# A hybrid decoder layer on eight cores: the transposes of the normalised tiles ahead of the input projection, by DMA in place of TensorE

**Trace summary.** One profiled execution on the slowest core, in us unless ns is written; L12 is line 12 of the kernel. 1 busy time (PEld: TensorE's weight loads), 2 busy tenths in 40 slices (PEclk: granted clock), 3 DMA queues, 4 the chain that ended last, 5 costly groups with the idle time before them and its releaser, 6 DMA issues.

```text
span 2364.1 us, 36183 instructions; the slowest of 8 cores (2343.1 to 2364.1 us)
## 1 busy us (share of the span) xinstructions
PE 2101.6 (89%) x10752; PEld 1013.3 (43%) x10960; DVE 1079.4 (46%) x2074; ACT 1053.0 (45%) x2233; POOL 144.8 (6%) x247
## 2 busy tenths in 40 slices
PE   4769887899999989999799798999899997998798
PEld 2334343444444434444344444444444443444343
DVE  4354443544455334553455335554445533444333
ACT  2443533336444455453433354443644445544312
POOL 2000000000000000000000000000000000000000
PEclk9879999999999999999899899999999999999899
DMA  9937899852335313254144822345233531324233
GB/s 209 166 97 150 172 193 201 211 200 77 121 116 196 135 54 125 99 183 147 64 147 135 243 108 99 129 141 204 82 116 116 196 126 54 108 90 162 105 130 138
DMA packets 86147, 327.73 MB, mean 139 GB/s; under 512 B 7416, under 2 KB 44680, under 8 KB 57168
## 3 DMA queue, kind: packets, MB, share of 16 engines
q0 software_dynamic: 67024, 243.62, 37.7%
q1 hardware_dynamic: 18944, 81.79, 9.7%
HBM read 317.07 MB, written 46.14 MB: 154 GB/s over the span
## 4 chain that ended last, share of the span: by engine, by line
PE 69%; DMA 9%; ACT 8%; DVE 6%; issue 6%; ACTq 0%; another core or an unknown queue 0%; SPq 0%; DVEq 0%; POOL 0%; POOLq 0%
PE pbank L796 17%; PE pbank L788 16%; PE pbank L633 8%; PE pbank L745 4%; PE pbank L752 4%; PE pbank L637 4%; PE pbank L671 4%; PE pbank L679 4%; PE pbank L780 3%; DMA sb_xt<-x 2%; ACT sb_xn L817 2%; DMA sb_wsl<-w_up 2%; PE pbank L627 1%; ACT sb_PT L860 1%; DVE sb_x L1082 1%
## 5 line engine op out<-in xcount | busy, mean ns | idle before, releaser
L788 PE MATMUL pbank<-sb_hAC,sb_wsl 128*128 128x512 bf16 (+2 forms) x2197 | 488.8, 370 | 63.9 <-DVE sb_hAC L963 48.5
L860 ACT ACTIVATE sb_PT<-pbank 128x512 bf16<-128x512 f32 (+3 forms) x640 | 328.8, 532 | 463.6 <-DVE pbank L1017 359.2
L796 PE MATMUL pbank<-sb_wsl,sb_big 128*128 128x512 bf16 x2005 | 475.9, 382 | 19.7 <-DVE sb_big L1090 8.8
L1082 DVE TENSOR_TENSOR sb_x<-pbank,sb_x 128x512 f32<-128x512 f32 x384 | 260.8, 688 | 268.5 <-PE pbank L796 182.1
L788 PEld LDWEIGHTS pbank<-sb_hAC,sb_wsl 128*128 128x128 bf16 x2240 | 212.6, 100 | 294.1 <-issue 85.4
L796 PEld LDWEIGHTS pbank<-sb_wsl,sb_big 128*128 128x128 bf16 x2048 | 199.1, 98 | 255.4 <-issue 30.0
L1090 DVE TENSOR_TENSOR sb_big<-sb_rtmp 128x512 bf16<-128x512 bf16 x256 | 108.5, 425 | 312.4 <-ACT sb_rtmp L919 311.1
L633 PE MATMUL pbank<-sb_hAC,sb_wsl 128*128 128x512 bf16 x1002 | 232.9, 386 | 13.0 <-DMA sb_wsl<-w_in 9.2
L919 ACT ACTIVATE sb_rtmp<-pbank 128x512 bf16<-128x512 f32 x256 | 151.0, 596 | 192.0 <-PE pbank L788 188.9
L679 PE MATMUL pbank<-sb_PT,sb_VA 128*128 128x512 bf16 (+3 forms) x597 | 207.4, 349 | 27.1 <-ACT sb_PT L860 26.6
L671 PE MATMUL pbank<-sb_QTx,sb_KTx 73*128 73x512 bf16 (+3 forms) x640 | 225.3, 355 | 5.3 <-ACT sb_rtmp L919 2.5
(11 more groups left out here) (127 smaller groups left out, 1868.6 us busy)
## 6 DMA issues: line engine op xcount, KB each, us to landing
sb_wsl<-wcopy POOLq DMA_DIRECT2D x196, 1024.0 KB, 5.4
wcopy<-sb_wsl SPq DMA_DIRECT2D x28, 1024.0 KB, 9.6
sb_x<-x SPq DMA_DIRECT2D x32, 512.0 KB, 10.4
out<-sb_x SPq DMA_DIRECT2D x32, 512.0 KB, 4.9
sb_xt<-x SPq DMA_DIRECT2D x28, 512.0 KB, 4.5
sb_wsl<-w_xkv POOLq DMA_DIRECT2D x8, 1024.0 KB, 12.3
sb_wsl<-w_up POOLq DMA_DIRECT2D x8, 1024.0 KB, 17.7
sb_wsl<-w_down POOLq DMA_DIRECT2D x8, 1024.0 KB, 21.0
```

The costliest lines, as they stand in the source:

```text
L788: i = e.matmul(bank[:, c0:c1], wk[:, k, cb * 128:(cb + 1) * 128], hAC[:, HC, k, c0:c1], start=k == 0, stop=k == 7)
L796: i = e.matmul(bank[:, :], big[:, k, tsl], wk[:, k, :], start=k == 0, stop=k == 7)
L860: e.activation(PT[:, j.n % 3, j.c:512], bank[:, j.c:512], AF.Exp).then_inc(S["ex.act"], 1)
L1082: e.tensor_tensor(xs, bank[:, :], xs, ALU.add).then_inc(S[j.kind + ".dve"], 1)
```

**Old kernel.**

| | before |
|---|---|
| time, median of 3 runs | 2368.85 us (2363.77 to 2463.64) |
| the profiled execution: its time, its span | 2365.66 us, 2364.1 us (cores 2343.1 to 2364.1) |
| granted clock of TensorE, by core | 0.965 to 0.972 |
| busy share: TensorE, VectorE, ScalarE, GpSimd | 89%, 46%, 45%, 6% |
| chain that ended last: TensorE, DMA, ScalarE, VectorE, issue | 69%, 9%, 8%, 6%, 6% |
| DMA queues: from GpSimd (software), from SyncE (hardware), share of 16 engines | 37.7%, 9.7% |

**Reference program.**

```python
h = rms_norm(x, norm_mix)                       # feeds the input projection
qa, ka, va, qg, kg, vg, glr, rg = split(h @ w_in)          # 3088 columns
o_a = moba_attention(qa, ka, va, rp_table)      # 8 heads of 64: own block of 256 keys and 3 chosen past ones
log_a = log_sigmoid(glr @ w_gate_up + b_gate) / 16
o_g = gla_chunked(qg, kg, vg, log_a)            # gated linear attention, 4 heads
o_g = rms_norm(o_g, g_norm) * silu(rg)
x = x + concat([o_a, o_g]) @ w_out
h = rms_norm(x, norm_xattn)
m = rms_norm(mem, norm_mem)                     # 256 memory tokens
x = x + cross_attention(h @ w_xq, m @ w_xkv) @ w_xo        # 4 heads of 256
h = rms_norm(x, norm_mlp)
x = x + square(relu(h @ w_up)) @ w_down         # 4096 hidden
return rms_norm(x, norm_final)
```

**Modification.** For the 24 tiles of groups 2 to 7, a job `normd` takes the place of `norm2`: SyncE waits for the scaled tile and for the end of the last projection that reads the old `hAC`, and issues eight transposing DMAs of 128x128 from `xn` straight into `hAC`. It stands in the list right behind `norm1`. Two filler steps later `normg` lets VectorE multiply the tile in place by the gain, once all eight transfers have landed, and the first projection waits for it. A half of `xn` is now held until its transposes (of either kind) have ended, and the two filler steps in between no longer have to be finished before the residual adds begin. The other 76 tiles keep the TensorE transposes.

```diff
--- before.py
+++ after.py
@@ -46,6 +46,8 @@
     col: int = 0
     at: int = 0
     xn: int = 0
+    slot: int = 0
+    hold: tuple = ()
 
 
 class Plan:
@@ -63,6 +65,8 @@
         self.known = {}
         self.x_loads = 0
         self.x_last = 0
+        self.xn_used = [(), ()]
+        self.norms = 0
 
     def n_of(self, kind):
         return self.count.get(kind, 0)
@@ -166,7 +170,8 @@
     ngrp = nseq * NG
 
     def norm1(src, s, g, t):
-        j = P.add("norm1", src=src, s=s, g=g, t=t)
+        n = P.n_of("norm1")
+        j = P.add("norm1", src=src, s=s, g=g, t=t, slot=n % 2, hold=P.xn_used[n % 2])
         if src in ("op", "xo"):
             j.at = P.n_of(src)
         elif src != "first":
@@ -177,7 +182,16 @@
         return j
 
     def norm2(gain, dst, t):
-        P.add("norm2", bank=P.pool(), frees=("norm2.dve",), c=gain, dst=dst, col=t * 128)
+
+        P.norms += 1
+        j = P.add("norm2", bank=P.pool(), frees=("norm2.dve",), c=gain, dst=dst, col=t * 128, slot=(P.norms - 1) % 2, at=P.norms)
+        P.xn_used[j.slot] = (("norm2.pe", j.n + 1),)
+
+    def normd(i, t):
+
+        P.norms += 1
+        j = P.add("normd", col=t * 128, slot=(P.norms - 1) % 2, at=P.norms, xn=4 * i)
+        P.xn_used[j.slot] = (("nd", 128 * (j.n + 1)),)
 
     def project_qkv(i, slot):
 
@@ -186,7 +200,7 @@
         hn = P.n_of("norm2")
         w = P.slab("w_in", 0)
         for cb in range(4):
-            P.add("qp", bank=P.pool(), frees=("qp.act", "qp.dve"), w=w, c=cb, xn=hn, **a)
+            P.add("qp", bank=P.pool(), frees=("qp.act", "qp.dve"), w=w, c=cb, xn=hn, at=P.n_of("normg"), **a)
             slot(0, 1)
             if cb == 1:
                 yield
@@ -309,9 +323,10 @@
             P.add("gf", bank=P.pool(), frees=("gf.dve",), **a[t])
             if norms:
                 norm1("x", (i + 1) // NG, (i + 1) % NG, t)
-                yield True
-                yield True
-                norm2(0, HA, t)
+                normd(i + 1, t)
+                yield False
+                yield False
+                P.add("normg", col=t * 128)
             yield False
 
     def filler(i):
@@ -540,7 +555,7 @@
                 "up.act fsq.act fln.act fr.act "
                 "const.dve t5c.dve start.dve xn.dve norm2.dve qp.dve kp.dve ks.dve gp.dve vg.dve gm.dve top.dve "
                 "gate.dve t5.dve ho.dve gq.dve gc.dve gr.dve gn.dve ge.dve gf.dve kx.dve vx.dve op.dve xv.dve xo.dve up.dve "
-                "dn.dve fin.dve "
+                "dn.dve fin.dve normg.dve nd "
                 "cst blk aug wgl mask t5in gfin xt w0 w1 w2 k0 k1 k2 out0 out1 out2 out3 x1_0 x1_1 x1_2 x1_3").split():
             S[name] = st.enter_context(nc.semaphore(name.replace(".", "_")))
 
@@ -622,13 +637,15 @@
                 if j.w >= 0:
                     e.wait_ge(S["w%d" % (j.w % 3)], 16 * (j.w // 3 + 1))
                 if j.kind == "norm2":
-                    e.wait_ge(S["xn.dve"], j.n + 1)
+                    e.wait_ge(S["xn.dve"], j.at)
                     for k in range(8):
-                        i = e.transpose(pbh[j.b][:, k * 128:(k + 1) * 128], xn[:, j.n % 2, k * 128:(k + 1) * 128], ident_b[:])
+                        i = e.transpose(pbh[j.b][:, k * 128:(k + 1) * 128], xn[:, j.slot, k * 128:(k + 1) * 128], ident_b[:])
                     i.then_inc(S["norm2.pe"], 1)
                 elif j.kind in ("qp", "kp", "gp", "rp"):
                     if j.kind == "qp":
                         e.wait_ge(S["norm2.dve"], j.xn)
+                        if j.at:
+                            e.wait_ge(S["normg.dve"], j.at)
                     for k in range(8):
                         i = e.matmul(bank[:, :], wk[:, k, j.c * 128:(j.c + 1) * 128], hAC[:, HA, k, :], start=k == 0, stop=k == 7)
                     i.then_inc(S[j.kind + ".pe"], 1)
@@ -812,9 +829,9 @@
                     else:
                         e.wait_ge(S["xt"], j.at)
                         src = xt[:, :]
-                    if j.n >= 2:
-                        e.wait_ge(S["norm2.pe"], j.n - 1)
-                    e.activation(xn[:, j.n % 2, :], src, AF.Square, accum_out=ssq).then_inc(S["ssq.act"], 1)
+                    for name, value in j.hold:
+                        e.wait_ge(S[name], value)
+                    e.activation(xn[:, j.slot, :], src, AF.Square, accum_out=ssq).then_inc(S["ssq.act"], 1)
                     e.wait_ge(S["ssq.act"], j.n + 1)
                     e.activation(lnv, ssq, AF.Ln, bias=EPS, scale=1.0 / D).then_inc(S["lnv.act"], 1)
                     e.wait_ge(S["lnv.act"], j.n + 1)
@@ -957,11 +974,15 @@
                     src = xt[:, :] if j.src in ("x", "mem") else x1[:, j.t, :]
                     sl = 3 * (j.n % 16)
                     e.wait_ge(S["rstd.act"], j.n + 1)
-                    e.tensor_scalar(xn[:, j.n % 2, :], src, stat[:, sl + 2:sl + 3], None, ALU.mult).then_inc(S["xn.dve"], 1)
+                    e.tensor_scalar(xn[:, j.slot, :], src, stat[:, sl + 2:sl + 3], None, ALU.mult).then_inc(S["xn.dve"], 1)
                 elif j.kind == "norm2":
                     e.wait_ge(S["norm2.pe"], j.n + 1)
                     e.tensor_tensor(hAC[:, j.dst, :, j.col:j.col + 128], pbh[j.b].rearrange("p (a b) -> p a b", b=128),
                                     gains[j.c].unsqueeze(2).to_broadcast([128, 8, 128]), ALU.mult).then_inc(S["norm2.dve"], 1)
+                elif j.kind == "normg":
+                    e.wait_ge(S["nd"], 128 * (j.n + 1))
+                    ht = hAC[:, HA, :, j.col:j.col + 128]
+                    e.tensor_tensor(ht, ht, gains[0].unsqueeze(2).to_broadcast([128, 8, 128]), ALU.mult).then_inc(S["normg.dve"], 1)
                 elif j.kind == "qp":
                     e.wait_ge(S["qp.pe"], j.n + 1)
                     e.tensor_scalar(QTx[0:64, 2 * j.c + 1, :], bank[64:128, :], 0.125, None, ALU.mult).then_inc(S["qp.dve"], 1)
@@ -1120,6 +1141,12 @@
                     e.wait_ge(S["fin.dve"], j.n + 1)
                     t0 = j.g * G + j.t * 128
                     e.dma_start(out=out_d[j.s, t0:t0 + 128, :], in_=x1[:, j.t, :]).then_inc(S["out%d" % j.t], 16)
+                elif j.kind == "normd":
+                    e.wait_ge(S["xn.dve"], j.at)
+                    e.wait_ge(S["rp.pe"], j.xn)
+                    for k in range(8):
+                        e.dma_start(out=hAC[:, HA, k, j.col:j.col + 128], in_=xn[:, j.slot, k * 128:(k + 1) * 128],
+                                    transpose=True).then_inc(S["nd"], 16)
                 elif j.kind == "mt":
                     e.wait_ge(S["mt.act"], j.n + 1)
                     for h in range(8):
```

**After the run.** New time over old: 1.0752, so slower.

| | before | after |
|---|---|---|
| time, median | 2369.73 us (2363.77 to 2463.64) | 2545.52 us (2539.48 to 2551.59) |
| ratio | | 1.0752, 95% interval 1.0721 to 1.0784 |
| the profiled execution: its time; its spans by core | 2365.66 us; 2343.1 to 2364.1 | 2543.57 us; 2510.2 to 2542.0 |
| granted clock of TensorE, by core | 0.965 to 0.972 | 0.935 to 0.943 |

The medians and ranges are over all executions, while every ratio leaves out those in which the cores of a die ran at a lower clock, such as the one of 2463.64 us.

What follows compares the result with a forecast made beforehand. The prediction took TensorE to bound the kernel: 2368.9 us, less 15.5 us of removed transposes, plus 10 us of TensorE time lost to VectorE's waits, gives 2363 us, with 2340 to 2435 us 8 times in 10.

Steps and rivals of the forecast that it cites:

- That TensorE bounds the kernel where the change acts: Cross-attention and MLP of the chunk before: TensorE busy for 89% of the span, 69% of the chain that ends last.
- The step that failed: SyncE's transfers for one tile: eight issues at 0.33 us plus the best landing, 3.4 us, give 6.0 us.
- The landing itself: Transfers from SyncE: a load of x lands 3.4 to 4.5 us after its issue; 3.4 us was used.
- The place of the multiply in VectorE's order: At the old eviction's place, 4 and 7 us after the scaled tile is ready in the two tiles shown.
- The price of a wait: VectorE held about 2 us at the earlier slot, mostly covered; 0.4 us of TensorE per tile, 10 us for 24.
- The rival that came nearest: Pieces sharing DMA engines land after 12 us, VectorE stands 5 to 8 us: 2449 us; slower by over 2%: 0.27.
- The gain: On TensorE, 192 of 800 transposes go: 15.5 us of the 64.6 us that all 800 cover.

**Why the prediction was wrong.**

The main cause: VectorE stands in its order in front of the in-place multiply until the last of eight transposing DMAs has landed, 7.3 us for each of 24 tiles, 174.9 us in all on the slowest core (core 7). The adds behind the multiply stand too, TensorE runs dry behind them, and its mean granted clock falls, from 0.968 to 0.935 on that core. With the multiply alone moved 10 to 16 us later in VectorE's order, that wait was 13.8 us and the time 1.1% over before in place of 7.5%; with the old kernel, the transposes sent as extra work into a scratch tile and that one wait added, the loss was back at 7.6%.

- **That TensorE bounds the kernel where the change acts.** Held: it was busy for 89% before, and in the tile that was looked at it stood 6.5 us behind VectorE's wait of 7.5 us.
- **The step that failed: "eight issues and the best landing give 8 x 0.33 + 3.4 = 6.0 us".** The price of an issue was taken from a plain load of x. A transposing DMA held SyncE for 1.20 us in the median (1.08 to 2.47), and eight of them in a row for 9.8 to 11.4 us. The landing itself was sized about right: 3.7 us in the median, where 3.4 was forecast. So the multiply started 11 to 17 us after the scaling of its tile, not 6. The place of the multiply in VectorE's order was read well, 4 and 7 us after the scaling in two tiles; over the 24 it lay 2.7 to 9.0 us after it, and the rest was a wait. With four pieces per tile in place of eight (the other half left out) the wait was 2.3 us per tile and the time 0.95% over before: the issues, one behind the other, set it.
- **The price of a wait.** The prediction expected a wait of up to 2 us per tile that TensorE would mostly bridge, and allowed 0.4 us of TensorE per tile. In the tile that was looked at VectorE stood 7.5 us and TensorE 6.5 us: it had little in hand, since the bias adds and residual adds that feed it and free its banks stand behind the multiply. Then came what the prediction didn't have at all: after the stop the granted clock was 0.52 for 6 us, and eight matmuls took 3.57 us in place of 1.89. Over core 7 the idle time of TensorE rose by 135.5 us and its busy time by 49.4 us, with 192 transposes fewer.
- **The rival that came nearest.** As the strongest way to a loss the prediction named transposes that land 12 us after the tile is ready, a wait on VectorE, and 4 us of TensorE lost per tile, 2449 us in all. The chain from the late landing to TensorE was right, and 12 us fell into the measured 11 to 17; but no row had given the 12 or the 4 us. The reason that it gave, small pieces that share the DMA engines with the weights, is not the one found: a piece landed 3.7 us after its issue in the median, and the quickest issue still took 1.08 us, so eight of them cannot take under 8.6 us. And the price was short: (2545.5 - 2368.9) / 24 = 7.4 us per tile, with the gain already taken off.
- **The gain.** 15.5 us was read from 64.6 us of TensorE time for 800 transposes. Leaving out 168 of the 192 and adding nothing gave a ratio of 0.9984 (0.9963 to 1.0005), at most 9 us, although the busy time of the 168 was 10.3 us. Why not all of it came back is open.
- **What was not seen: SyncE's order.** With the multiply moved later 1.1% was left. In the first chunk (group of 512 tokens) that prepares tiles by DMA, SyncE stood 74.2 us for scaled tiles, and the copies of the converted weights behind that wait went out late, so that buffers for weight slabs came free late; TensorE's wait for those slabs rose from 3.7 to 28.0 us on core 7. With the four tiles of that chunk back on TensorE the ratio was 1.0028 (1.0002 to 1.0055). That run shows the place; that the order of the queue is the reason rests on the waits in the trace. What makes up the last 0.28% was not tested.

The Trainium skill, VectorE: DVE Perf Modes, section The three transpose paths, gives 1309 ns for a 128x128 transpose by DMA and 390 ns on TensorE. The first agrees with what the queue was held for in this trace: 10.56 us for eight issues in a row are 1.32 us each, and the median of all 192 is 1.20 us. For TensorE the trace of the kernel before shows the eight pieces of a tile in 0.61 us, 0.08 us each in a row. By that page's figure the eight would have been estimated at 10.5 us, past the place of the multiply.

**What to carry to other kernels.**

Price a transfer that an engine waits for in its order by the issue time of its own kind, times the number of pieces, plus one landing, and compare that with the time from the data being ready to the waiter's place: here about 14 us against 4 to 7. Put the waiter behind that, or all that stands after it in the order waits too, although the engine itself is half idle. A wait put into a queue that also issues other transfers (here 74 us on SyncE) delays those as well.

**What the runs showed of the hardware.**

- A transposing DMA of 128x128 bf16 from SyncE held its queue for 1.08 to 2.47 us, median 1.20; a plain load of 512 KB held it for 0.33 us in the median. The transposes landed 2.2 to 8.8 us after their issue, median 3.7. A tile of 256 KB in eight pieces so took about 14 us, some 18 GB/s. The Trainium skill, Advanced Engine Details and Errata, section X-Bar Transpose (TRN2), says that such transposes are as fast as plain DMAs. Pieces of this size issued from one queue were not: the plain load of 512 KB landed 4.5 us after its issue in the median.
- After a stop of 6.5 us TensorE's granted clock was 0.52 over the next 6 us, about the 1.2 GHz level, and 1.00 over the 11 us after those.
